# A two-layer NSA/FoX mixer kernel: FoX's key bias from turned rows, values placed beside the next scores, softmax scaling shared by GpSimd and VectorE

## What was changed

Five things are changed.

- FoX's key bias: `fcum` is turned once a layer into rows of heads by tokens, negated, and split into an fp32r high and an fp32r low part (`frow`). Each head's bias is two products of a broadcast one-hot column (`head_one`) with all the keys, where it was one fp32 product for each 128 keys.
- The values of step u-1 are issued just before the scores of step u+1, and both half units of projection follow the transposes. The cumulated sum goes into the other output bank.
- GpSimd scales maps 0 and 1, VectorE maps 2 and 3, each with its own semaphore.
- VectorE takes the next scores ahead of the low part of the last output, except in step 8.
- Some semaphores are merged or dropped, and the negated copy of `logf` is dropped.

```diff
+        frow = [hTh[0:FH, 0, :], hTl[0:FH, 0, :]]
+        head_one = hTh[0:FH, 1, 0:FH]
+        FROW_AT = CUM_AT + 1
+        FROW_C = 128
...
             def attention(L):      # GpSimd
-                    pu = pbuf[:, u % 2, :, 0:nk]
-                    pool.tensor_tensor(pu, pu, free(norm_col(u), [[1, MAPS], [0, nk]]), ALU.mult).then_inc(p_scaled, 1)
+                    pu = pbuf[:, u % 2, 0:MAPS // 2, 0:nk]
+                    pool.tensor_tensor(pu, pu, free(norm_col(u), [[1, MAPS // 2], [0, nk]]), ALU.mult)\
+                        .then_inc(p_scaled, 1)
...
                 def scores(u):     # TensorE, FoX
-                                for j in range(t + 1):
-                                    mm = pe.matmul(ps[:, 4 + hh, aa * SEQ + j * P:aa * SEQ + nk],
-                                                   free(logf[:, 3, j, head:head + 1], [[0, P]]), tri[:, 0:nk - j * P],
-                                                   start=False, stop=(j == t), skip_group_check=True)
+                                for part in range(2):
+                                    mm = pe.matmul(ps[:, 4 + hh, aa * SEQ:aa * SEQ + nk],
+                                                   free(head_one[:, head:head + 1], [[0, P]]), frow[part][:, 0:nk],
+                                                   start=False, stop=(part == 1), skip_group_check=True)
                 def turn_probs(u):
                     for m in range(MAPS):
+                        if m == MAPS // 2:
+                            pe.wait_ge(p_scaled_dve, a0 + u + 1)
...
                 for u in range(N_ATT):     # TensorE
+                    if u:
+                        if u - 1 == CUM_AT:
+                            pe.wait_ge(fcum_set, L + 1)
+                        if u - 1 == FROW_AT:
+                            pe.wait_ge(frow_lo, L + 1)
+                        values(u - 1)
                     if u + 1 < N_ATT:
                         if u + 1 == N_NSA:
                             pe.wait_ge(fox_set, 3 * (L + 1))
+                            pe.wait_ge(frow_lo, L + 1)
                         scores(u + 1)
                     turn_probs(u)
                     if u == CUM_AT:
-                        pe.wait_ge(y_lo, a0 + CUM_AT)
+                        pe.wait_ge(y_lo, a0 + CUM_AT - 1)
...
-                                mm = pe.matmul(ps[:, (CUM_AT + 1) % 2, C_AT + t * FH:C_AT + (t + 1) * FH],
+                                mm = pe.matmul(ps[:, CUM_AT % 2, C_AT + t * FH:C_AT + (t + 1) * FH],
...
-                    halves = halves_done(u) - halves_done(u - 1)
-                    if halves:
+                    if u == FROW_AT:
+                        pe.wait_ge(fcum_set, L + 1)
+                        pe.wait_ge(y_lo, a0 + FROW_AT - 1)
+                        for t in range(TT):
+                            mm = pe.transpose(ps[0:FH, FROW_AT % 2, FROW_C + t * P:FROW_C + (t + 1) * P],
+                                              fcum[:, t, :], ident)
+                        mm.then_inc(frow_turned, 1)
+                    for _ in range(halves_done(u) - halves_done(u - 1)):
                         next(work)
-                    values(u)
-                    if halves > 1:
-                        next(work)
+                values(N_ATT - 1)
...
+                    if u == FROW_AT:       # ScalarE, after exps(u + 1)
+                        act.activation(head_one, ident[0:FH, 0:FH], ACT.Copy)
+                        act.wait_ge(frow_turned, L + 1)
+                        act.activation(frow[0], ps[0:FH, FROW_AT % 2, FROW_C:FROW_C + SEQ], ACT.Copy, scale=-1.0)\
+                           .then_inc(frow_hi, 1)
...
                     ins.then_inc(norm_set, 1)      # VectorE, factors(u)
+                    dve.wait_ge(norm_set, a0 + u + 1)
+                    nk = P * (t + 1)
+                    pu = pbuf[:, u % 2, MAPS // 2:MAPS, 0:nk]
+                    dve.tensor_tensor(pu, pu, free(st[:, 10:11], [[1, MAPS // 2], [0, nk]]), ALU.mult)\
+                        .then_inc(p_scaled_dve, 1)
...
-                    if u:                          # VectorE, step u
+                    if u == N_NSA:
                         out_lo(u - 1)
                     if u + 1 < N_ATT:
                         scores(u + 1)
+                    if u and u != N_NSA:
+                        out_lo(u - 1)
                     if u == CUM_AT:
                         dve.wait_ge(cum_full, L + 1)
...
-                        link(dve.tensor_scalar(logf[:, 3, :, :], logf[:, 2, :, :], -1.0, None, ALU.mult))
                         dve.nop().then_inc(logf_set, 1)
+                    if u == FROW_AT:
+                        dve.wait_ge(frow_hi, L + 1)
+                        dve.scalar_tensor_tensor(frow[1], ps[0:FH, FROW_AT % 2, FROW_C:FROW_C + SEQ], -1.0,
+                                                 frow[0].bitcast(F32), ALU.mult, ALU.subtract).then_inc(frow_lo, 1)
```

More of the change, by code:

```diff
@@ L324, in hybrid_kernel @@
         dve_step = sem("dve_step")
-        eps_set, tab_set, vrow_full, vrow_set, pe_turned, pe_cols_set, cbias_full = (
-            sem("eps_set"), sem("tab_set"), sem("vrow_full"), sem("vrow_set"), sem("pe_turned"), sem("pe_cols_set"),
+        constants_set, vrow_full, vrow_set, pe_turned, pe_cols_set, cbias_full = (
+            sem("constants_set"), sem("vrow_full"), sem("vrow_set"), sem("pe_turned"), sem("pe_cols_set"),
             sem("cbias_full"))
         kcv_full, cscores_full, cum_full = sem("kcv_full"), sem("cscores_full"), sem("cum_full")
+        fcum_set = sem("fcum_set")
+        frow_turned, frow_hi, frow_lo = sem("frow_turned"), sem("frow_hi"), sem("frow_lo")
         turned, split_hi, split_lo = sem("turned"), sem("split_hi"), sem("split_lo")
@@ L338, in hybrid_kernel @@
             sem("cs_exp"), sem("cs_prob"), sem("pct_turned"), sem("pct_set"), sem("cs_sub"))
-        s_ready, s_taken, negmax_set, exp_done, norm_set, p_scaled = (
-            sem("s_ready"), sem("s_taken"), sem("negmax_set"), sem("exp_done"), sem("norm_set"), sem("p_scaled"))
+        s_ready, s_taken, negmax_set, exp_done, norm_set, p_scaled, p_scaled_dve = (
+            sem("s_ready"), sem("s_taken"), sem("negmax_set"), sem("exp_done"), sem("norm_set"), sem("p_scaled"),
+            sem("p_scaled_dve"))
         pt_ready, pt_copied, o_ready, y_hi, y_lo = (
@@ L347, in hybrid_kernel @@
         out_done = sem("out_done")
-        x_stored, acc_cleared, numbered = sem("x_stored"), sem("acc_cleared"), sem("numbered")
+        rows_stored, numbered = sem("rows_stored"), sem("numbered")
         router_in, router_hi, router_lo = sem("router_in"), sem("router_hi"), sem("router_lo")
@@ L351, in hybrid_kernel @@
         acc_scaled = sem("acc_scaled")
-        top_set, texp_set, picks_set, routed, flag_set = (
-            sem("top_set"), sem("texp_set"), sem("picks_set"), sem("routed"), sem("flag_set"))
+        top_set, texp_set, picks_set, flag_set = (
+            sem("top_set"), sem("texp_set"), sem("picks_set"), sem("flag_set"))
         route = pbuf[:, 1, 2:4, :].rearrange("p a b -> p (a b)")
@@ L398, in __init__ @@
                     self.hi_ready, self.lo_ready, self.unit_used = own("hi_ready"), own("lo_ready"), own("unit_used")
-                self.pick_set, self.pt_full, self.pt_set = own("pick_set"), own("pt_full"), own("pt_set")
+                self.pick_set, self.pt_full = own("pick_set"), own("pt_full")
                 self.xe_full, self.xe_hi, self.xe_lo = own("xe_full"), own("xe_hi"), own("xe_lo")
@@ L581, in _ @@
             norm_loads(1, 1)
-            pool.dma_start(x_rows.rearrange("(t p) n -> p t n", p=P), x[:, :, :]).then_inc(x_stored, 16)
+            pool.dma_start(x_rows.rearrange("(t p) n -> p t n", p=P), x[:, :, :]).then_inc(rows_stored, 16)
             pool.memset(xrows, 0.0).then_inc(rows_zero, 1)
@@ L587, in _ @@
                 pool.dma_start(acc_rows[p][0:SEQ, :].rearrange("(t p) n -> p t n", p=P), free(xrows, [[0, TT], [1, D]])
[L588 to L591, removed]
+                               ).then_inc(rows_stored, 16)
+                pool.dma_start(acc_rows[p][SEQ:SEQ + P, :], xrows).then_inc(rows_stored, 16)
+            pool.wait_ge(rows_stored, 16 * 5)
             pool.tensor_scalar(acc, x[:, :, :], ALPHA, None, ALU.mult).then_inc(acc_scaled, 1)
@@ L713, in biases @@
             def biases():
-                pe.wait_ge(tab_set, 1)
+                pe.wait_ge(constants_set, 2)
                 pe.wait_ge(onehot_in, 32)
@@ L1405, in _ @@
             act.dma_start(ident, io["table"][:, 0:P]).then_inc(ident_in, 16)
-            act.wait_ge(eps_set, 1)
+            act.wait_ge(constants_set, 1)
             act.activation(stats[:, 0, 0:1], eps[:, 0:1], ACT.Copy)
@@ L1483, in body @@
                             act.wait_ge(S.pt_full, 1)
-                            act.activation(pickT, ps[:, 1, 0:SEQ], ACT.Copy).then_inc(S.pt_set, 1)
```

(8 more changed lines are left out.)

## What the kernel has to compute

```python
def forgetting_attention(q, k, v, log_f):
    F = jnp.cumsum(log_f, axis=1)
    F_k = F.transpose(0, 2, 1)
    def block(args):
        c, qb, Fq = args
        t = c * Q_BLOCK + jnp.arange(Q_BLOCK)
        s = jnp.einsum('bqhd,bkhd->bhqk', qb, k).astype(jnp.float32) * scale
        s = s + (Fq.transpose(0, 2, 1)[..., None] - F_k[:, :, None, :])
        p = masked_softmax(s, key_pos[None, :] <= t[:, None], -1)
        return jnp.einsum('bhqk,bkhd->bqhd', p.astype(v.dtype), v)
    ...

def hybrid_mixer(x, ...):
    ...
    log_f = jax.nn.log_sigmoid(fox_f + f_bias)
    y_nsa = nsa_attention(q, k_c, v_c, k_s, v_s, k_w, v_w, gates, rel_bias)
    y_fox = forgetting_attention(fq, fk, fv, log_f)
    merged = g_nsa * (y_nsa @ w_nsa_br) + g_fox * (y_fox @ w_fox_br)
    return merged @ w_o
```

## The kernel as it stood

| what | value |
|---|---|
| time, median (range) of 3 runs | 1673.07 us (1672.18 to 1675.37) |
| profiled execution: its own time, its span | 1672.94 us, 1671.1 us |
| mean granted TensorE clock | 0.98 |
| busy share: PE, DVE, ACT, POOL | 96%, 74%, 61%, 6% |
| 100 to 136 us (NSA, layer 0): PE, DVE, ACT, POOL busy | 35.67, 21.27, 24.30, 10.43 us of 36 |
| 150 to 165 us (FoX, layer 0): PE, DVE, ACT, POOL busy | 15.00, 11.89, 9.38, 4.71 us of 15 |
| 575 to 590 us (FoX, layer 1): PE, DVE, ACT, POOL busy | 15.00, 11.61, 9.38, 4.54 us of 15 |

### Its profile

How to read it: one execution, slowest core, us unless ns; L and a number is a source line. 1 busy time by engine, 2 the same in 40 slices (tenths; PEclk the granted TensorE clock), 3 DMA queues, 4 the chain that set the end, 5 groups by cost and what they waited for, 6 DMA issues and landing times.

```text
span 1671.1 us, 21685 instructions
## 1 busy us (share of the span) xinstructions
PE 1602.8 (96%) x8238; PEld 1335.7 (80%) x8238; DVE 1239.0 (74%) x979; ACT 1024.9 (61%) x908; POOL 101.7 (6%) x69
## 2 busy tenths in 40 slices
PE   8999989999799998799999999999999999999996
PEld 8887767888698776688888888888888888888784
DVE  4555574444656556588898888888888988888886
ACT  4565434344346543477777777777777777777773
POOL 1022100000001211100000000000000000000000
PEclk9999989999899999799999999999999999999998
DMA  8633455545253344699999999999999999999992
GB/s 295 220 127 118 145 208 177 185 156 201 101 180 123 111 167 148 255 363 372 360 401 370 367 391 365 381 374 376 374 384 365 383 387 358 392 368 371 397 371 94
DMA packets 68814, 471.37 MB, mean 282 GB/s; under 512 B 8018, under 2 KB 8178, under 8 KB 14608
## 3 DMA queue, kind: packets, MB, share of 16 engines
q1 hardware_dynamic: 62784, 450.73, 70.8%
q0 software_dynamic: 5824, 19.73, 4.4%
q10 hardware_dynamic: 144, 0.07, 0.0%
HBM read 460.00 MB, written 10.49 MB: 282 GB/s over the span
## 4 chain that ended last, share of the span: by engine, by line
PE 58%; DVE 3%; ACT 2%; issue 1%; POOL 0%; ACTq 0%; DVEq 0%
PE ps L648 18%; PE ps L650 18%; PE ps L649 18%; DVE lo L1936 2%; PE ps L1087 1%; ACT hi L1440 1%; PE ps L1051 0%; PE ps L1132 0%; PE ps L690 0%; POOL pbuf L560 0%; DVE small L2013 0%; DVE x L1791 0%; DVE toep L1791 0%; DVE x L1794 0%; DVE toep L1794 0%
## 5 line engine op out<-in xcount | busy, mean ns | idle before, releaser
L1936 DVE TENSOR_TENSOR lo<-raw,hi 128x2048 fp32r<-128x2048 f32 x335 | 762.9, 2290 | 113.8 <-ACT hi L1440 113.4
L1440 ACT ACTIVATE hi<-raw 128x2048 fp32r<-128x2048 f32 x333 | 636.8, 1916 | 127.1 <-PE ps L650 127.1
L648 PE MATMUL ps<-hi,yTh 128*128 128x512 f32 (+1 forms) x1024 | 393.3, 387 | 5.6 <-DVE lo L1936 3.2
L650 PE MATMUL ps<-hi,yTl 128*128 128x512 f32 (+1 forms) x1024 | 386.6, 380 | 0.0
L649 PE MATMUL ps<-lo,yTh 128*128 128x512 f32 (+1 forms) x1024 | 386.5, 380 | 0.0
L1545 DVE TENSOR_TENSOR lo<-raw,hi 128x2048 fp32r<-128x2048 f32 (+2 forms) x71 | 154.3, 2178 | 117.8 <-ACT hi L1197 116.2
L1197 ACT ACTIVATE hi<-raw 128x2048 fp32r<-128x2048 f32 (+2 forms) x95 | 174.6, 1842 | 98.3 <-PE ps L650 95.5
L648 PEld LDWEIGHTS ps<-hi,yTh 128*128 128x128 f32 (+1 forms) x1024 | 187.6, 183 | 45.1 <-DVE lo L1936 4.4
L650 PEld LDWEIGHTS ps<-hi,yTl 128*128 128x128 f32 (+1 forms) x1024 | 187.6, 183 | 39.2
L649 PEld LDWEIGHTS ps<-lo,yTh 128*128 128x128 f32 (+1 forms) x1024 | 187.8, 183 | 35.8
L648 PE MATMUL ps<-hi,hTh 128*128 128x512 f32 x536 | 210.9, 394 | 3.3 <-DVE hTl L1959 1.8
(11 more groups left out here) (224 smaller groups left out, 1428.9 us busy)
## 6 DMA issues: line engine op xcount, KB each, us to landing
raw<-in_expert_stream SPq DMA_DIRECT2D x336, 1024.0 KB, 7.2
raw<-in_stream SPq DMA_DIRECT2D x87, 1024.0 KB, 4.8
raw<-in_stream SPq DMA_DIRECT2D x4, 576.0 KB, 10.7
lng<-in_ln_g POOLq DMA_DIRECT2D x4, 512.0 KB, 4.0
lng<-in_ln_b POOLq DMA_DIRECT2D x4, 512.0 KB, 5.8
raw<-in_stream SPq DMA_DIRECT2D x4, 512.0 KB, 3.2
acc_rows<-kv POOLq DMA_DIRECT2D x2, 1024.0 KB, 11.3
bias_rows<-ptb POOLq DMA_DIRECT2D x1, 1536.0 KB, 35.9
```

Source lines behind the costliest of these rows:

```text
L648: pe.matmul(out, stat_h, mov_h, start=start, stop=False, skip_group_check=True)
L650: return pe.matmul(out, stat_l, mov_h, start=False, stop=stop_, skip_group_check=True)
L1440: act.activation(hi[:, unit.n % CONV, :], raw[:, unit.n % RAW, :], ACT.Copy).then_inc(S.hi_ready, 1)
L1936: dve.tensor_tensor(lo[:, s, :], raw[:, unit.n % RAW, :], hi[:, s, :].bitcast(F32), ALU.subtract).then_inc(S.lo_ready, 1)
```

## Expected

TensorE was taken to set the pace of the attention steps, with slack on VectorE, ScalarE and GpSimd. The terms 9 - 1 + 3 + 4 - 1 = 14 us gave 1659 us, range 1652 to 1668, with a 0.89 chance of faster.

## On the chip

The edit saved 0.72% of the run time.

The changed kernel took 1660.49 us (median of four runs, 1657.58 to 1661.29) against 1672.62 us, a ratio of 0.9928 with a 95% interval of 0.9914 to 0.9941. In a second comparison, five runs beside eleven of the kernel before, it was 0.9923 (0.9911 to 0.9936). About 12 us are gone; the profiled span fell from 1671.1 to 1658.7 us.

A forecast was written before the change was run, and what follows sets the result against it.

The forecast's parts named there:

- The bias products: FoX key-bias blocks on TensorE: 0.5 us less in each of four short steps, 1.8 us in each of four long ones, 9 us.
- additions: Turned rows of the FoX bias: six small transposes a layer and some switches of type, about 1 us in all.
- The seams: Values on TensorE, moved from between projections to beside the next scores: about 0.15 us saved in 22 steps, 3 us.
- The waits for the scaling: TensorE's 6.9 us of waiting for GpSimd's scaling: about 4 us should go with half the maps on VectorE.
- New waits: TensorE: 1 us lost, as the product with the NSA branch follows its last values by only one block of scores.
- the forecast way to a slower kernel: VectorE delivers scores and converted weights too late in 24 steps, 0.4 us a step beyond the saving: 1683 us; chance slower 0.04.
- The fewer semaphores: Semaphores merged or dropped: worth nothing.

## Afterwards

### Why the prediction was right, and which of its terms were off

The prediction said that TensorE's queue sets the pace of the attention steps and that what is taken from it comes off the end: 14 us in all, 1659 us. The time fell by 12.1 us, from 1672.62 to 1660.49 us (ratio 0.9928, 0.9914 to 0.9941), and the main cause is the one named: in the attention stretches, between the first turned maps and the last, TensorE needs 6.18 us less in layer 0 and 6.55 us less in layer 1, while the rest of the span changed by 0.3 us. Taken back one at a time, the three parts cost 5.7 us (products), 3.2 us (values) and 4.0 us (scaling) in those stretches, 12.9 us together for the 12.7 us that all of them gave. So they add up within the accuracy of the count; that it is within 0.2 us is in part luck, since one wait of TensorE for a converted weight in layer 1 was 0.5, 0.2, 0 and 0.9 us in these four traces. By medians of five or six runs they cost 5.4, 4.2 and 4.5 us.

**The bias products, forecast at 9 us less 1 us of additions, gave 5.7 us.** This is the term that was mis-sized. The largest single gain is in the long FoX steps: the block from the first bias product to the first turned map took 2.72 us and takes 1.13 us, 1.59 us less in each of four. The prediction had 1.8 us there, 0.2 us too much because it set the old block with the tail of its last product (2.88 us) against the new one without, and 0.5 us in each short step. The short steps gave nothing, 1.03 us against 0.99 us. It took the 0.06 us between products of 128 columns from a row whose stationary operand had 32 columns; the bias has 128, and its products start 0.11 us apart. With the bias cut to 32 stationary columns, which leaves 96 of 128 queries without it, they started 0.06 us apart, and with 96 columns 0.085 us, while the products of 256 keys stayed at 0.115 to 0.117 us throughout. The shape in the row, "128*32", had shown it. The Trainium skill's page "TensorE: Matmul & The Clock Gate", section "LDWEIGHTS (loading the stationary operand)", puts the load at columns divided by 1.2 in nanoseconds, whatever the number of rows: 107, 80 and 27 ns for 128, 96 and 32 columns. The traces come out 5 to 6% above that, at 112 and 85 ns from start to start; at 32 columns the moving operand of 128 columns paces instead, at 60 ns. The additions were smaller than the 1 us set down: the turned rows lengthen one step by 0.25 us a layer.

**The seams, forecast at 3 us, gave 3.2 us by the traces.** A block of plain fp32 values between one-pass projections loses 0.08 us on entry (0.31 us where 0.23 us is usual) and 0.10 us on leaving. With the values put back there, eight of the eleven step distances in layer 1 grew by 0.19 to 0.29 us; one shrank by 0.33 us, as a wait of 0.5 us for a converted weight fell away, and two stayed. The forecast had 0.15 us in 22 steps; what the traces show is about 0.23 us in 16, 3.6 us, less 0.4 us of waits. So the kind of gain was right, and the close agreement of the sum is in part luck.

**The waits for the scaling, forecast at 4 us, gave 3.3 us between the two kernels.** TensorE waited 6.9 us for GpSimd before and 3.6 us after. With all four maps back on GpSimd in the changed kernel, it waited 4.0 us more outside the first step of layer 0, and the two stretches grew by 4.0 us: 4.6 us in the steps of 256 keys and 0.4 us by a longer wait for a converted weight, less 0.9 us for the wait described next. What remains of the wait is mostly the first step of layer 0, where 2.3 us are left of 2.8. It varies with no change of the kernel (4.2 us in a second trace), and most of it goes back to when a transfer lands, as the last section shows.

**New waits were forecast at 1 us and came to 0.9 us, for another reason than the one given.** The profile counts only two idle times of 0.2 us, but by the starts a projection in step 9 of each layer begins 0.45 us later after the turned maps than before (1.30 us and not 0.85 us). The prediction put the wait down to the NSA branch's product following its last values too closely. In fact the projection behind that product waits until VectorE has gated it, and VectorE is late because it has scaled two maps first, and because its conversion of weights took 2.06 us beside GpSimd's scaling. With all four maps scaled by GpSimd and the values left in their new place, the 0.45 us is gone in both layers. So the forecast way to a slower kernel, VectorE too late with its added work, came about in this one step of twelve but not in the others: its share of the span rose from 74% to 76% and TensorE's waits for converted weights in the attention of layer 1 were 0.7 us before and 0.5 us after.

The fewer semaphores were taken as worth nothing. No run isolates them; the three parts leave -0.2 us for everything else, so nothing points to a gain from them beyond some tenths of a microsecond.

### What to carry to other kernels

When the spacing of small products is read from a trace, match the stationary columns as well as the moving ones. The one-pass products here were paced by the larger of loading their weights (0.11 us for 128 columns) and moving their data (0.06 us for 128 columns, 0.115 us for 256), and 8 rows of contraction in place of 128 bought nothing: 0.06 us with 32 stationary and 128 moving columns either way. That is shown for these products only; the scores, plain fp32 with 64 rows, ran eight recorded matmuls of 128 stationary and 128 moving columns in 0.65 us. Replacing products of plain fp32 by one-pass ones paid where it left fewer records or the moving operand was wider than the stationary one. At 256 keys 16 records became 8, and the block lost 1.59 of 2.72 us; an estimate from the short block (0.99 us for eight records of 128 columns) puts about 1.0 us of that to the eight records of 128 columns that are gone, and 0.6 us to the shorter distance of the others. At 128 keys eight records stayed eight, as wide as the stationary operand, and nothing was gained. On an engine that is busy throughout, put blocks of another type side by side: each one left alone cost about 0.2 us. And before work is moved to an engine with time to spare, look for the one place where the busy engine waits for it: here that took back 0.9 us of a gain of 4.9 us.

### What the runs showed of the hardware

**GpSimd and VectorE held each other up.** In the kernel before, VectorE's conversion of weights began just ahead of GpSimd's scaling of four maps of 256 keys:

```profile
99.70 1.22 DVE L1558 TENSOR_TENSOR lo<-raw,hi 128x1024 fp32r<-128x1024 f32 x1
```

```profile
80.23 1.89 POOL L560 TENSOR_TENSOR pbuf<-pbuf,stats 128x1024 f32<-128x1024 f32 x1 [4.46 <-DVE stats L1733]
...
99.86 2.81 POOL L560 TENSOR_TENSOR pbuf<-pbuf,stats 128x1024 f32<-128x1024 f32 x1 [8.20 <-DVE stats L1733]
```

The scaling took 1.89 us at 80 us and 2.81 us beside the conversion, 0.92 us more. After the change VectorE scales first, and the conversion that follows runs into GpSimd's instruction (VectorE, GpSimd, VectorE by start):

```profile
99.71 0.69 DVE L1772 TENSOR_TENSOR pbuf<-pbuf,stats 128x512 f32<-128x512 f32 x1
99.75 1.54 POOL L569 TENSOR_TENSOR pbuf<-pbuf,stats 128x512 f32<-128x512 f32 x1 [8.39 <-DVE stats L1763]
100.32 2.06 DVE L1588 TENSOR_TENSOR lo<-raw,hi 128x1024 fp32r<-128x1024 f32 x1
```

Now GpSimd is done after 1.54 us and it is the conversion that takes 2.06 us, 0.84 us more than its usual 1.22 us. That is where the rest of VectorE's added busy time comes from (the 48 conversions took 60.2 us before and 70.1 us after). It is off TensorE's path in most steps, but not in step 9 of each layer, where the gating of the NSA product stands behind it and TensorE's projection begins 0.45 us later. The two engines act as if one of such instructions at a time had the memory, the one that came first. The Trainium skill's "GPSIMD Engine Reference", section "1. Specifications", has the SBUF interfaces shared with VectorE, with contention where VectorE has two SBUF inputs; the traces agree. How much of the 4.0 us that the scaling's new place gave is due to the halved work and how much to GpSimd no longer meeting the conversion was not separated: no run held the conversion back with all maps on GpSimd.

**The first wait of layer 0 goes back to a transfer.** The profile puts it down to GpSimd, but GpSimd waits for VectorE's factors, and VectorE's first scores wait for the transfer of the bias table `toep`, in the changed kernel and in its second trace:

```profile
66.79 0.69 DVE L1740 TENSOR_TENSOR pbuf<-ps,toep 128x512 f32<-128x512 f32 x1 [3.84 <-DMA toep<-bias_rows]
68.08 0.69 DVE L1740 TENSOR_TENSOR pbuf<-ps,toep 128x512 f32<-128x512 f32 x1 [4.14 <-DMA toep<-bias_rows]
```

In eight traces this instruction began between 66.03 and 68.08 us, and the first turned maps 9.08 or 9.09 us later where VectorE scales two maps and 9.28 us later where GpSimd scales all four. So splitting the scaling gave 0.2 us there, and the rest of the wait's variation (1.7 to 4.2 us) is when the transfer lands and when TensorE arrives.

**Where that wait was longer, TensorE's clock fell.** TensorE's granted clock in 4 us stretches around the first turned maps, in the eight traces. All but the kernel before and the changed kernel itself (two traces) have one part of the change altered: the values again between the halves of a projection, the bias again in plain fp32 products, all four maps again scaled by GpSimd, or the bias products cut to 32 or 96 stationary columns.

| kernel | wait before the first turned maps | 72-76 us | 76-80 us | 80-84 us |
|---|---|---|---|---|
| values taken back | 1.7 us | 1.00 | 1.00 | 1.00 |
| 32 stationary columns | 1.7 us | 1.00 | 1.00 | 1.00 |
| changed kernel | 2.3 us | 1.00 | 0.57 | 1.00 |
| kernel before | 2.8 us | 0.91 | 0.66 | 1.00 |
| products taken back | 3.1 us | 0.85 | 0.50 | 0.79 |
| scaling taken back | 3.4 us | 1.00 | 0.50 | 0.65 |
| 96 stationary columns | 3.4 us | 0.95 | 0.50 | 0.70 |
| changed kernel once more | 4.2 us | 0.87 | 0.50 | 0.78 |

At the lower level, 1.2 GHz, the products of 256 columns that follow start 0.21 us apart and not 0.12 us. From the turned maps of step 0 to those of step 1 it took 7.97 us with the values taken back, where the clock did not fall, 9.27 us in the changed kernel and 9.83 us in its second trace. The wait differs between two traces of the same kernel (2.3 and 4.2 us), and the second reached the end of layer 0's attention 1.86 us later, of the 2.1 us by which its span was longer. So this wait is one source of the spread of a few microseconds in the run times, and the reason why layer 0 was counted from step 1 above. The traces show the two together and don't isolate the wait as the cause of the fall.
